# Five selections made in parts within the prompt attention, and an earlier gather of cached keys

**Profiler page.** How to read it: one execution, slowest core, us unless ns; L and a number is a source line. 1 busy time by engine, 2 the same in 40 slices (tenths; PEclk the granted TensorE clock), 3 DMA queues, 4 the chain that set the end, 5 groups by cost and what they waited for, 6 DMA issues and landing times.

```text
span 2343.6 us, 27461 instructions
## 1 busy us (share of the span) xinstructions
PE 1735.7 (74%) x9013; PEld 898.1 (38%) x9014; DVE 1071.3 (46%) x2310; ACT 629.0 (27%) x976; POOL 244.4 (10%) x365
## 2 busy tenths in 40 slices
PE   3499996467765543996889759889952667798984
PEld 2264553355331111564556433333322333233333
DVE  2501224882828898763202343233345952233325
ACT  1301122003626642652210222111223141111112
POOL 0000000000130000003500011110030002111003
PEclk9699997668995555998889869999975777899996
DMA  5300001001157740007720067656650027776546
GB/s 214 152 0 2 6 4 29 11 6 26 36 154 262 267 179 0 2 1 251 279 87 1 2 219 244 238 203 228 206 175 26 4 76 255 275 240 252 171 149 224
DMA packets 128446, 302.24 MB, mean 129 GB/s; under 512 B 29245, under 2 KB 71737, under 8 KB 122185
## 3 DMA queue, kind: packets, MB, share of 16 engines
q1 hardware_dynamic: 86033, 148.29, 19.0%
q0 software_dynamic: 35392, 127.38, 15.8%
q10 hardware_dynamic: 6912, 25.17, 2.7%
HBM read 457.97 MB, written 40.20 MB: 213 GB/s over the span
## 4 chain that ended last, share of the span: by engine, by line
PE 38%; DVE 12%; DMA 8%; issue 4%; ACT 2%; POOL 1%; SPq 1%; POOLq 0%; DVEq 0%; ACTq 0%
PE ps L2047 12%; PE ps L2061 6%; PE ps L1759 5%; DMA arena<-in_w_up_dram 4%; DMA arena<-y_rows,slots 2%; PE ps L2032 2%; PE ps L1640 1%; PE ps L1989 1%; PE ps L1698 1%; PE ps L1650 1%; PE ps L1672 1%; DVE arena L2549 1%; DVE arena L1420 1%; DVE hT L564 1%; PE ps L1720 1%
## 5 line engine op out<-in xcount | busy, mean ns | idle before, releaser
L2047 PE MATMUL ps<-arena,hT 128*64 x768 | 357.7, 621 | 55.1 <-issue 25.7
L2048 PE MATMUL ps<-arena,hT 128*64 128x512 f32 x768 | 357.8, 621 | 0.0
L2287 DVE COPY arena<-arena 128x4096 f32 x48 | 110.4, 2301 | 299.4 <-PE ps L2048 260.6
L2047 PEld LDWEIGHTS ps<-arena,hT 128*64 128x64 f32 x768 | 105.5, 143 | 269.0 <-issue 269.0
L2061 PE MATMUL ps<-arena,hT 128*64 x384 | 175.0, 598 | 5.9 <-DVE arena L2295 5.9
L2062 PE MATMUL ps<-arena,hT 128*64 128x512 f32 x384 | 175.0, 598 | 0.0
L437 PE MATMUL ps<-arena,hT 128*128 128x512 f32 (+5 forms) x576 | 172.9, 462 | 1.2 <-ACT arena L522 1.2
L437 PEld LDWEIGHTS ps<-arena,hT 128*128 128x128 f32 (+1 forms) x576 | 93.6, 183 | 75.4 <-issue 70.4
L1759 PE MATMUL ps<-hT,arena 128*128 128x352 f32 x384 | 116.8, 468 | 0.6 <-DVE hT L1907 0.6
L1403 ACT ACTIVATE arena<-arena,ints 128x768 f32<-128x768 f32 (+2 forms) x96 | 99.1, 1033 | 59.0 <-DVE ints L1450 46.8
L2120 ACT ACTIVATE hT<-ps 128x256 f32<-128x256 f32 x48 | 18.4, 384 | 345.7 <-PE ps L2048 345.7
(11 more groups left out here) (473 smaller groups left out, 2937.7 us busy)
## 6 DMA issues: line engine op xcount, KB each, us to landing
arena<-in_w_gate_dram SPq DMA_DIRECT2D x48, 1024.0 KB
arena<-in_w_up_dram SPq DMA_DIRECT2D x48, 1024.0 KB
arena<-in_w_down_dram SPq DMA_DIRECT2D x48, 1024.0 KB
arena<-in_w_gate_dram POOLq DMA_DIRECT2D x48, 1024.0 KB
arena<-in_w_up_dram POOLq DMA_DIRECT2D x48, 1024.0 KB
arena<-in_w_down_dram POOLq DMA_DIRECT2D x48, 1024.0 KB
arena<-in_w_ada_dram SPq DMA_DIRECT2D x40, 1024.0 KB, 5.1
y_rows<-hT ACTq DMA_DIRECT2D x48, 512.0 KB, 2.8
```

The source lines that it names most:

```text
L2047: pe.matmul(ps[0:HP, 2 + k % 2, :], v.xt[:, k % 2, d, 0:HP], v.wa[:, bass.ds(slot + d * 512, 512)], start=(d == 0), stop=(d == DT - 1))
L2048: last = pe.matmul(ps[HP:P, 2 + k % 2, :], v.xt[:, k % 2, d, HP:P], v.wf[:, d * 512:d * 512 + 512], start=(d == 0), stop=(d == DT - 1))
L2287: mark(dve.tensor_copy(v.wf[:, 0:4096], v.wb[:, bass.ds(slot, 4096)]), s["dve_cg"], nth(i, k, 1) + base)
```

**Starting point.**

- median of 3 runs: 2351.11 us (2344.01 to 2352.9)
- profiled execution: 2345.28 us, span 2343.6 us
- mean granted clock of TensorE: 0.834
- TensorE (PE) busy: 1735.7 us, 74%
- VectorE (DVE) busy: 1071.3 us, 46%
- ScalarE (ACT) busy: 629.0 us, 27%
- GpSimd (POOL) busy: 244.4 us, 10%
- chain that ended last: PE 38%, DVE 12%, DMA 8%

**Task.**

```python
def block(args):
    qb, qib, wib, pb = args
    sc = indexer_scores(qib, wib, ki_all)
    sc = jnp.where(k_pos[None, None, :] <= pb[None, :, None], sc, -jnp.inf)
    _, idx = lax.top_k(sc, n_keep)                 # n_keep = 256
    k_sel, v_sel = gather_kv(idx)                  # prompt: rows of k, v; samples: rows of the paged cache
    return sparse_attend(qb, k_sel, v_sel, idx <= pb[None, :, None])

def sparse_attend(q, k_sel, v_sel, valid):
    ...
    s = jnp.einsum('btkgd,btnkd->btkgn', qg, k_sel) * hd ** -0.5
    s = jnp.where(valid[:, :, None, None, :], s, -jnp.inf)
    pr = jax.nn.softmax(s, axis=-1)
    return jnp.einsum('btkgn,btnkd->btkgd', pr, v_sel)
```

**Change tried.** The body of the selection loop becomes a function `select_mask` with four parts. Tiles 2 and 3 are still made ahead of the prompt attention; the parts of tiles 4 to 7 and of the samples are placed in VectorE's loop over pairs, one part per pair, from pair 8 to pair 27, so that the mask of tile t is made during tile t − 2. TensorE waits for the first mask instead of the seventh before the prompt attention, and for the seventh before the sample scores. The selections' scratch moves. Group 1 of the cached keys gets a buffer of its own in four pieces (one lies where the masks of the first tiles were) and is gathered once five prompt tiles are done; the other groups take the ring's buffers in another order. The loads of the two halves of `w_out` move too: one waits for four steps of keys and values instead of none, the other for four steps before the end instead of two.

```diff
-    for i in range(2, TT):
-        sample = i == TT - 1
-        ...
+    for i in (2, 3):
+        for part in range(4):
+            select_mask(dve, ch, m, s, i, part)
+
+def select_mask(dve, ch, m, s, i, part):
+    v = index_views(m)
+    sample = i == TT - 1
+    sc = v.iss if sample else mask_at(m, i)
+    width = SEGW if sample else P * (i + 1)
+    t = v.cand.bitcast(F32)[:, i - 2:i - 1]
+    eq, cum = m.at(SEL_EQ, width), m.rstd[:, 0:width]
+    need = v.cnt[:, 7:8]
+    if part == 0:
         if sample:
             ch(dve.tensor_scalar(need, v.part[:, 2:3], -1.0, float(KEEP), ALU.mult, ALU.add))
         else:
             ch(dve.tensor_scalar(cum, sc, t, None, ALU.is_gt, ALU.add, accum_out=need))
             ch(dve.tensor_scalar(need, need, -1.0, float(KEEP), ALU.mult, ALU.add))
         ch(dve.tensor_scalar(eq, sc, t, None, ALU.is_equal))
+    if part == 1:
         ch(dve.tensor_tensor_scan(cum, v.one.to_broadcast([P, width]), eq, v.part[:, 3:4] if sample else 0.0, ALU.mult, ALU.add))
+    if part == 2:
         ch(dve.scalar_tensor_tensor(eq, cum, need, eq, ALU.is_le, ALU.mult))
+    if part == 3:
         ch(dve.scalar_tensor_tensor(cum, sc, t, eq, ALU.is_gt, ALU.add))
         ...
         ch.mark(dve.tensor_scalar(sc, cum, -OFF, OFF, ALU.mult, ALU.add), s["dve_mask"], i - 1)
-SEL_EQ, SEL_CUM = 5640, 6672
+SEL_EQ = 9736
-KV, KTC, QBLK, PNX, PTN, OSB = 21376, 25472, 27520, 27776, 27808, 27936
+KV, KTC, QBLK, PNX, PTN, OSB = 21376, 25472, 20704, 20960, 20992, 21120
+KV_EARLY = (19680, 27520, 28544, 0)
-    v.kv = [m.at(x, 4, PGS, P) for x in (KV, KV2, WOUT)]
+    kv = [[m.at(x + PGS * P * b, PGS, P) for b in range(4)] for x in (KV, KV2, WOUT)]
+    early = [m.at(x, PGS, P) for x in KV_EARLY]
+    v.kv = [kv[0], early] + [kv[(0, 2, 1)[n % 3]] for n in range(2, 4 * NSEG)]
 # sync_attend
-        if half == 0:
-            sp.wait_ge(s["pe_kv"], 4 * NCH - 2)
+        sp.wait_ge(s["pe_kv"], 4 if half else 4 * NCH - 4)
 # pool_attend
         if n == 1:
+            pool.wait_ge(s["dve_o"], 5)
+        if n == 2:
             pool.wait_ge(s["dve_o"], TT - 1)
             pool.wait_ge(s["dve_steps"], step("dve_qblk"))
         if n >= 3:
             pool.wait_ge(s["pe_kv"], 2 * (n - 2))
 # tensor_attend
-    pe.wait_ge(s["dve_mask"], 7)
+    pe.wait_ge(s["dve_mask"], 1)
     for half in range(2):
         turn_keys(half, 0)
+        pe.wait_ge(s["dve_mask"], 7)
 # vector_attend, in the loop over pairs
+        if 4 * 2 <= n < 4 * 7:
+            select_mask(dve, ch, m, s, n // 4 + 2, n % 4)
```

More of the change, by code:

```diff
@@ L1613, in pool_attend @@
             col = (4 * half + b) * NSEG + seg
-            pool.indirect_dma_start(v.kv[n % 3][:, b].rearrange("p j d -> p (j d)"), None, src,
+            pool.indirect_dma_start(v.kv[n][b].rearrange("p j d -> p (j d)"), None, src,
                                     bass.IndirectOffsetOnAxis(ap=m.rows_past[:, col:col + 1], axis=0)).then_inc(s[f"kv_in{n % 3}"], 16)
@@ L1623, in chunk_of @@
 def chunk_of(v, n, b, g):
-    return v.kv[n // 2 % 3][:, b, CPG * (n % 2) + g, :]
+    return v.kv[n // 2][b][:, CPG * (n % 2) + g, :]
 def tensor_attend(pe, m, s, a, o):
     v, ps = attend_views(m), m.ps
-    pe.wait_ge(s["dve_mask"], 7)
+    pe.wait_ge(s["dve_mask"], 1)
     def products(n):
```

**Predicted.** The prediction took VectorE to bound blocks 2 to 6 and transfers partly the sample stage. 34.5 − 15.8 − 4, about 15 us, plus 9 us made 24 us less: 2327 us, range 2315 to 2341.

**After the run.** Faster: a run takes 1.1% less time than it did.

The changed kernel takes 2321.68 us (median of 5 runs, 2310.46 to 2330.9) against 2346.55 us before (median of 5, 2339.28 to 2352.9): 24.9 us less, a ratio of 0.9892 with a 95% interval from 0.9862 to 0.9923. Its profiled execution has a span of 2308.8 us and a mean granted clock of 0.849; the one shown of before had 2343.6 us and 0.834. Busy times hardly moved (TensorE 1728.5 us, VectorE 1071.1 us): the work is the same, its order isn't.

The account below looks back on a forecast made before the run.

Parts of the forecast that it names:

- The start: Before the prompt attention: TensorE can start after tile 3, no longer held for 34.5 us by the later selections.
- What the selections cost inside the attention: Blocks 2 to 6: adding 34.5 us to VectorE's 64.3 us in 83 us lengthens them by at least 15.8 us.
- waits that would remain: Blocks 2 to 6: VectorE doesn't stay full, as parts delay copies that the next matmuls await; another 4 us.
- The rival to the forecast: Blocks 2 to 6: TensorE's clock drops, some 40 us more, near 2367 us; chance of slower 0.05.
- the step that failed: Sample stage: gathering the second key group early removes its 8.3 us wait; 9 us in all with shrinking later waits.
- later waits for transfers: Sample stage: later gathers run one group further ahead, so some of these waits shrink, within the 9 us.

**Why the prediction came out, and the step of it that failed.**

The kernel became 24.9 us faster (2346.55 to 2321.68 us, ratio 0.9892); 24 us had been forecast. The main cause is the start of the prompt attention: TensorE no longer waits for VectorE to make five selections one after the other and starts 35.4 us earlier. VectorE has to do those selections within the attention instead, which makes it 19.0 us longer (140.4 to 159.4 us) and leaves 16.4 us. The second cause is a sample stage that is 9.8 us shorter (141.4 to 131.6). Taken one at a time: with the selections put back ahead of the attention, the rest of the change was worth 8.3 us (2344.58 to 2336.26, ratio 0.9968, 0.9947 to 0.9988); with the selections in parts and only the early gather of the second group of keys put back, the kernel kept all of its gain (2321.76 us, 0.9891).

**The start.** The forecast took the start to come earlier by the 34.5 us from the first operation of the first moved selection, that of tile 4, to the end of the last, that of the samples. 35.4 us were measured. This held.

**What the selections cost inside the attention.** The forecast added the 34.5 us to the 64.3 us for which VectorE was busy in 83 us of blocks 2 to 6 (the pairs of query tiles 2 to 6, which now hold the selections), and got a growth of at least 15.8 us, plus 4 us for waits that would remain. The five blocks grew by 20.2 us, from 82.93 to 103.10. The size held, its parts less well. VectorE still waited for 2.8 us in them (14.9 before), less than the 4 us. But 5.2 us more (103.10 − 95.13 busy − 2.8) lie between one operation and the next, some 0.025 us at each of 207; before, these were 3.7 us, and the forecast had counted them as room. A busy sum leaves such pauses out; a queue that is never empty still has them. Against that, the last part of the samples' selection, 2.6 us, fell behind these blocks. That the sum came out within half a microsecond is in part luck.

**Why the parts matter.** With the four parts of a selection in one pair instead of four, the same work made the attention 39.0 us longer instead of 19.0, and the kernel took 2340.07 us against 2344.58 (ratio 0.9973, 0.9945 to 1.0001): most of the gain was lost. Each of the five lumps stopped TensorE for 5.0 to 5.8 us, VectorE waited in the other pairs, 19.3 us in sum where it had waited 14.9 before the change, and TensorE's granted clock fell from 1.00 to as low as 0.50 (1.2 GHz) behind a lump. The pauses that a moved selection can use are short ones: VectorE's waits in the five blocks before were 1.3 us at most, in 26 places; only small pieces fit.

**The clock.** The rival to the forecast was that TensorE, held back by VectorE, would show a lower clock in the attention. In the profiled run of the changed kernel it was 1.00 in all five blocks, although TensorE was busy for only 79% of them (81.29 of 103.10 us). In two of the other runs with the same attention (the one with the gather put back and the one with most of the load of `w_out` early again) the clock dipped to 0.54 over one stretch of 3 us, near 909 us, behind a wait of 2.3 us for VectorE; in the changed kernel's own profile it stayed at 1.00 behind the same wait. The block with the dip took 1.4 us more there, 17.3 instead of 15.9. So the rival exists, at 1.4 us and not at the 40 us that it was priced at. The whole attention took 163.7 us in these two instead of 159.4; the rest of that lies outside the five blocks, where the clock rose later at the start and fell again before the end. The Trainium skill, in "TensorE: Matmul & The Clock Gate" (HAM oscillation — how this bites in real kernels), describes the clock falling back in a matmul kernel whose TensorE keeps waiting between its bursts. The traces agree: with the selections in lumps the clock was 0.54 right after a stop of 5.14 us, and with them spread it was 1.00 over waits for maxima of 1.2 us at most; the wait of 2.3 us was followed by either.

**The sample stage: the step that failed.** The forecast put 9 us on the early gather of the second group of keys, because TensorE had waited 8.3 us for that group. The stage became 9.8 us shorter, so the size held. But the forecast took the late gather for the whole cause of the wait, and put another line of the diff at nothing: the later load of `w_out`, the weights of the projection behind this stage, which takes most of the wait away without the gather. In the kernel before, 2 MB of `w_out` were issued at 1058.02 us and the 2 MB of the second group from 1058.73 us on; beside that load each gather took 13.8 to 14.0 us to land, without it 4.0 to 8.2 us. Moving only that load, in the kernel before, took the stage from 141.4 to 134.3 us and the time from 2343.85 to 2333.84 us (0.995, 0.9934 to 0.9967). With only the gather put back, in the changed kernel, the stage took 2.5 us more and the whole no longer (2321.76 us). The gather alone does as much: with it, and 1.5 of the 2 MB early again, the stage took 130.9 us. Each covers nearly all of the wait alone, so the two gains don't add, and whichever is undone isn't missed. The forecast also had later waits for transfers shrink; TensorE's waits for cached values went from 7.7 to 9.0 us. The Trainium skill states, in "DMA: Bandwidth & Descriptors" (Issuing engines are not separate DMA queues), that queues of different issuing engines run on the same DMA engines. The trace agrees: the load went out by SyncE's queue, the gathers by GpSimd's, and beside it the gathers took 13.9 us in the median instead of 6.0.

**What stays open.** The four traces with the early gather have a stage of 130.9 to 132.1 us, the two with the later load and no early gather 134.1 and 134.3 us. It isn't shown that the gather is worth this difference. In the trace with 134.3 us a wait of 2.9 us for the other half of `w_out` stands at the stage's end. In the trace with 134.1 us the first half of the stage, where the second group is awaited, took 65.3 us, and 64.1 to 65.8 us in the four with the early gather (74.8 us before the change). The rest lies in its second half (68.8 us against 65.0 to 67.6), whose first 16 transposes took 3.68 us there and 1.97 us in the shortest, so TensorE's clock is a likely cause that no run isolates.

**What to carry to other kernels.**

Work of a second engine that holds up the first can move into the first's busy stage at the price of the second's volume less its waits there, both read from that very stage; the short pauses between its operations are not room. Cut the work to the size of the waits: a lump stops the first engine, and here it cost it its clock too. Before a wait for a transfer is put down to its late issue, look at what else was issued beside it: here a load that wasn't needed for another 140 us made most of the wait, and moving it was one line. Where a diff has two remedies for one wait, try each alone in the kernel before as well: undone one at a time in the kernel after, each looks worthless.

**What the runs showed of the hardware that was not expected.**

A direct load of 2 MB issued 0.7 us ahead of twelve indirect gathers of 0.5 MB each more than doubled their time to land, 13.9 us in the median against 6.0, for every one of the twelve and not only for the first four. The last was issued at 1072.4 us, when the load, 11.3 us from issue to landing, was through. The gathers went out 1.24 us apart, which is 423 GB/s by their size, and the DMA engines moved 410 GB/s in the stretches behind the load; so the delay that the first had was handed on to the last. With the load in flight the engines were as busy (share 1.03) but moved 208 GB/s. And the clock of TensorE reacts to single stops: with the selections in lumps, behind a stop of 5.14 us, it was 0.54 over the next 5.4 us, where the matmuls of a pair's products took 2.08 us as one group instead of 1.13. A stop of 2.3 us was followed by a dip in two traces of the same attention and by none in a third.
